# Moving statistics, evacuations and turns among the projections of an attention stage

### What is the reference?

```python
for l in range(DEPTH_2):
    x = x + 0.5 * swiglu(rms_norm_2(x, ffn1_norm[l]), ...)
    h = rms_norm_2(x, mix_norm[l])
    z = h @ w_in[l]
    qa, ka, va, qs, ks_, vs, zg = jnp.split(z, splits, axis=-1)
    qa = rms_norm_2(qa.reshape(B, S, NA_HEADS, NA_HEAD_DIM), na_q_norm[l])
    ka = rms_norm_2(ka.reshape(B, S, NA_HEADS, NA_HEAD_DIM), na_k_norm[l])
    o_na = neighbourhood_attention(qa, ka, va, na_rpb[l])
    qs = rms_norm_2(...); ks_ = rms_norm_2(...)
    o_sw = sliding_window_gqa(qs, ks_, vs, t5_bias, sw_sink[l])
    g = jax.nn.sigmoid((zg + b_gate[l]).astype(jnp.float32)).astype(x.dtype)
    merged = g[:, :, 0] * (o_na @ w_branch_na[l]) + g[:, :, 1] * (o_sw @ w_branch_sw[l])
    x = x + merged @ w_out[l]
    x = x + 0.5 * swiglu(rms_norm_2(x, ffn2_norm[l]), ...)
```

### What does the change do?

Several pieces of work stand in another place of their engine's program. The local transposes follow the next query projection instead of standing between its blocks; the query statistic is taken before the window scores instead of inside the key projection; the window transposes stand ahead of block 6 of the value projection, with the key statistic ahead of block 4 (in the last pair they move from block 6 to block 4 of a gate projection). On ScalarE evac_q and gate_out(0) go ahead of the local copies, and evac_k and gate_out(1) ahead of the fourth group of exponentials. On VectorE a weight split and normed(3) go later. At the start of a layer the query statistic uses bank 6 instead of 4. project_k and project_v wait for roots by their own argument.

```diff
--- before.py
+++ after.py
@@ -1251,7 +1251,7 @@
                 hi(hb + 1, 0)
                 evac_k(hb, n0)
                 hi(hb + 1, 1)
-                root_of(n0 + 1, 4, root[:])
+                root_of(n0 + 1, 6, root[:])
                 root_of(n0 + 2, 0, rs[:])
                 evac_v(4 * l, hb + 1)
                 hi(hb + 2, 0)
@@ -1300,30 +1300,31 @@
                     act.activation(ks_cur[:], ks_dup[:, bass.ds(g, 1), :].rearrange("p a t -> p (a t)"),
                                    ACT.Copy).then_inc(vc_ready, 1)
                     root_of(nq + 2, 0, hidf[:])
-                    turned(J, 0)
-                    turned(J, 1)
-                    evac_odd(J)
-                    hi(pr + 2, 0)
                     if last:
                         act.wait_ge(qk_ready, nq + 1)
                         gate_out(0)
                     else:
                         evac_q(pr + 1, nq + 1)
+                    turned(J, 0)
+                    turned(J, 1)
+                    evac_odd(J)
+                    hi(pr + 2, 0)
+                    if not last:
+                        root_of(nq + 3, 6, root[:])
                     act.wait_ge(pv_mm, 1 + 4 * J + 2)
                     act.activation(rows_of(oh[:, bass.ds(j, 1), :].rearrange("p a t -> p (a t)")), window_order(pb[7][:]),
                                    ACT.Copy).then_inc(o_hi, 1)
-                    if not last:
-                        root_of(nq + 3, 6, root[:])
                     exps(J, j, 2)
-                    exps(J, j, 3)
                     if last:
                         gate_out(1)
                     else:
                         evac_k(pr + 1, nq + 2)
+                    exps(J, j, 3)
+                    if not last:
                         root_of(nq + 4, 0, rs[:])
+                    hi(pr + 2, 1)
                     turned(J, 2)
                     turned(J, 3)
-                    hi(pr + 2, 1)
                     if not last:
                         evac_v(J + 1, pr + 2)
                     hi(pr + 3, 0)
@@ -1941,12 +1942,14 @@
                     pe.wait_ge(vT_ready, 1 + J)
                     proj(pb[6][:], 0, between=between)
 
-                def project_k(pair, between={}):
+                def project_k(pair, nq):
                     chunk(pair, 1)
-                    proj(pb[0][:], 1, between=between)
-
-                def project_v(pair, between={}):
+                    pe.wait_ge(qk_root, nq - 1)
+                    proj(pb[0][:], 1)
+
+                def project_v(pair, nq, between={}):
                     chunk(pair, 0)
+                    pe.wait_ge(qk_root, nq)
                     proj(pb[6][:], 0, between=between)
 
                 def turn_even(J):
@@ -2019,9 +2022,9 @@
 
                 project_q(4 * l, hb)
                 head_stat(n0, sq[:, 0, :], 3)
-                project_k(hb)
-                head_stat(n0 + 1, sq[:, 0, :], 4)
-                project_v(hb + 1, {4: lambda: head_stat(n0 + 2, sq[:, 1, :], 0)})
+                project_k(hb, n0 + 1)
+                head_stat(n0 + 1, sq[:, 0, :], 6)
+                project_v(hb + 1, n0 + 1, {4: lambda: head_stat(n0 + 2, sq[:, 1, :], 0)})
                 pe.wait_ge(vs_ready, l + 1)
                 pe.wait_ge(qk_ready, n0 + 2)
                 both_scores(4 * l, True)
@@ -2042,17 +2045,16 @@
                     pe.wait_ge(qk_root, nq + 1)
                     proj(pb[0][:], 1)
                     turn_even(J)
-
-                    def turn_local():
-                        for u in range(2):
-                            turn(J, u)
-
-                    inside = {4: lambda: head_stat(nq + 2, sq[:, 1, :], 0), 6: turn_local}
+                    window_stat = {4: lambda: head_stat(nq + 2, sq[:, 1, :], 0)}
                     if last:
-                        gate(0, inside)
+                        gate(0, window_stat)
                     else:
-                        project_q(J + 1, pr + 1, inside)
+                        project_q(J + 1, pr + 1, window_stat)
+                    turn(J, 0)
+                    turn(J, 1)
                     turn_odd(J)
+                    if not last:
+                        head_stat(nq + 3, sq[:, 0, :], 6)
                     pe.wait_ge(qk_ready, nq + 2)
                     pe.wait_ge(vc_ready, 2 * (J + 1))
                     pe.wait_ge(pt_ready, 4 * J + 2)
@@ -2063,17 +2065,10 @@
                         pe.wait_ge(qk_root, nq + 2)
                         gate(1)
                         pe.wait_ge(mg_gate, G_EACH * l + 1)
-                        gate(2, {6: lambda: turn_window(J)})
+                        gate(2, {4: lambda: turn_window(J)})
                     else:
-                        pe.wait_ge(qk_root, nq + 2)
-                        project_k(pr + 1, {1: lambda: head_stat(nq + 3, sq[:, 0, :], 6)})
-
-                        def stat_and_turn():
-                            head_stat(nq + 4, sq[:, 1, :], 0)
-                            turn_window(J)
-
-                        pe.wait_ge(qk_root, nq + 3)
-                        project_v(pr + 2, {6: stat_and_turn})
+                        project_k(pr + 1, nq + 3)
+                        project_v(pr + 2, nq + 3, {4: lambda: head_stat(nq + 4, sq[:, 1, :], 0), 6: lambda: turn_window(J)})
                         pe.wait_ge(qk_ready, nq + 4)
                         pe.wait_ge(pt_ready, 4 * J + 4)
                         both_scores(J + 1, True)
@@ -2890,15 +2885,16 @@
                     normed(1)
                     low(pr + 1, 1)
                     qk(nq + 2, stemp[:], hidf[:], sn[:], False).then_inc(qk_ready, 1)
+                    scores(2)
                     low(pr + 2, 0)
-                    scores(2)
                     scores(3)
                     normed(2)
-                    normed(3)
                     dve.wait_ge(o_hi, 2 * J + 1)
                     remainder(j, pb[7][:], True).then_inc(o_lo, 1)
                     if not last:
                         normed_q(nq + 3)
+                    normed(3)
+                    if not last:
                         normed_k(nq + 3)
                     low(pr + 2, 1)
                     if not last:
```

### What did one profiled run look like?

The page is one execution under the profiler, slowest core; times in us unless marked ns, Lnnn a source line. Parts: engine busy times, 40 slices in busy tenths (PEclk is TensorE's granted clock), DMA queues, the critical chain, the costliest instruction groups (busy, mean ns, idle before and its releaser), DMA issues.

```text
span 2831.9 us, 46250 instructions
## 1 busy us (share of the span) xinstructions
PE 2708.5 (96%) x16150; PEld 2333.9 (82%) x16150; DVE 1987.1 (70%) x2869; ACT 1453.7 (51%) x2182; POOL 129.4 (5%) x74
## 2 busy tenths in 40 slices
PE   4989899998999999999999999999999999999999
PEld 3765588886999877888899987999877888899987
DVE  7736389997899565653699957899555664589954
ACT  3344458885555335763455535555335763455532
POOL 2430111100000000000000000000000000000000
PEclk8999889999999999999999999999999999999999
DMA  6730389994232232113323232232223112323222
GB/s 277 274 134 16 125 290 409 405 405 167 93 105 92 97 110 99 59 61 112 104 90 104 89 112 96 90 104 89 97 91 125 60 58 94 121 91 105 90 95 98
DMA packets 95246, 377.60 MB, mean 133 GB/s; under 512 B 10832, under 2 KB 11104, under 8 KB 92896
## 3 DMA queue, kind: packets, MB, share of 16 engines
q1 hardware_dynamic: 89072, 348.69, 34.9%
q0 software_dynamic: 4608, 16.78, 1.5%
q10 hardware_dynamic: 1456, 10.66, 0.9%
HBM read 363.50 MB, written 16.78 MB: 134 GB/s over the span
## 4 chain that ended last, share of the span: by engine, by line
PE 83%; DVE 7%; issue 5%; ACT 4%; POOL 1%; DMA 0%; SPq 0%; ACTq 0%; DVEq 0%; POOLq 0%
PE pb L1395 15%; PE pb L1397 15%; PE pb L1396 15%; PE pb L1797 10%; PE pb L1799 10%; PE pb L1798 10%; PE pb L1981 1%; PE pb L2013 1%; PE pb L1937 1%; ACT SP L1277 1%; DVE hid L2692 1%; POOL w_lo L598 1%; DVE g_wl L2513 1%; PE pb L1665 0%; PE pb L1990 0%
## 5 line engine op out<-in xcount | busy, mean ns | idle before, releaser
L1797 PE MATMUL pb<-bl,g_wh 128*128 128x256 f32 x2464 | 702.1, 285 | 14.7 <-DVE bl L2603 5.8
L1798 PE MATMUL pb<-bh,g_wl 128*128 128x256 f32 x2464 | 698.3, 283 | 0.0
L1799 PE MATMUL pb<-bh,g_wh 128*128 128x256 f32 x2464 | 698.1, 283 | 0.0
L1797 PEld LDWEIGHTS pb<-bl,g_wh 128*128 128x128 f32 x2464 | 473.8, 192 | 20.1 <-issue 8.3
L1798 PEld LDWEIGHTS pb<-bh,g_wl 128*128 128x128 f32 x2464 | 474.0, 192 | 1.6 <-issue 1.4
L1799 PEld LDWEIGHTS pb<-bh,g_wh 128*128 128x128 f32 x2464 | 474.0, 192 | 0.0
L2642 DVE TENSOR_TENSOR w_lo<-raw,w_hi 128x1024 fp32r<-128x1024 f32 x164 | 200.5, 1223 | 199.6 <-ACT w_hi L673 198.8
L1395 PE MATMUL pb<-hl,w_hi 128*128 128x512 f32 (+1 forms) x688 | 285.4, 415 | 32.3 <-DVE hl L2141 17.8
L673 ACT ACTIVATE w_hi<-raw 128x1024 fp32r<-128x1024 f32 x194 | 204.1, 1057 | 187.4 <-PE pb L1397 175.5
L1397 PE MATMUL pb<-hh,w_hi 128*128 128x512 f32 (+1 forms) x688 | 271.1, 394 | 0.0
L1396 PE MATMUL pb<-hh,w_lo 128*128 128x512 f32 (+1 forms) x688 | 271.0, 394 | 0.0
(11 more groups left out here) (453 smaller groups left out, 5547.7 us busy)
## 6 DMA issues: line engine op xcount, KB each, us to landing
raw<-in_wstream SPq DMA_DIRECT2D x220, 512.0 KB, 3.3
m_raw<-in_moe_stream SPq DMA_DIRECT2D x96, 512.0 KB, 5.9
g_own<-in_gu_stream SPq DMA_DIRECT2D x44, 768.0 KB, 4.2
raw<-in_gu_stream SPq DMA_DIRECT2D x44, 768.0 KB, 4.2
m_first<-in_moe_stream SPq DMA_DIRECT2D x48, 512.0 KB, 6.0
hf<-in_moe_stream SPq DMA_DIRECT2D x48, 512.0 KB
ada_ring<-in_ada SPq DMA_DIRECT2D x8, 2048.0 KB, 9.0
g_own<-in_gu_stream SPq DMA_DIRECT2D x44, 256.0 KB, 3.1
```

Of the source, the lines that this page charges most:

```text
L1797: pe.matmul(o, lh, rl, start=first and k == 0, stop=False, skip_group_check=True)
L1798: pe.matmul(o, ll, rh, start=False, stop=False, skip_group_check=True)
L1799: m = pe.matmul(o, lh, rh, start=False, stop=k == 3, skip_group_check=True)
```

### What were the times without the change?

| quantity | before |
|---|---|
| median time of 3 runs | 2833.71 us (2832.72 to 2833.77) |
| profiled execution: own time / span of the trace | 2833.71 us / 2831.9 us |
| mean granted TensorE clock of the profiled execution | 0.983 |
| PE (TensorE matmul) busy | 2708.5 us, 96% |
| PEld (TensorE weight load) busy | 2333.9 us, 82% |
| DVE (VectorE) busy | 1987.1 us, 70% |
| ACT (ScalarE) busy | 1453.7 us, 51% |
| chain that ended last | PE 83%, DVE 7%, issue 5%, ACT 4% |

### Faster or slower?

Run time went up by 0.97%.

The changed kernel takes 2861.74 us (median of 4 runs, 2858.65 to 2867.4) against 2833.74 us before; the ratio is 1.0097, 95% interval 1.0078 to 1.0117. By this ratio it is slower by 0.97%; the medians are 28.0 us apart.

A forecast was written before the change was run, and what follows sets the result against it. TensorE was taken to bound the attention stage, with work only moved. Looped pairs +7 us, last pairs +5 us and layer starts +6 us summed to about +18 us: 2851 us, range 2838 to 2859 us.

The forecast's parts named there:

- TensorE bounds the stage: Attention stage: TensorE busy 39.46 of 40 us, work only moves, so the gain is at most about 0.7 us a pair.
- The local copies end late: Looped pair: four local copies (2.07 us) queue behind evac_q, so TensorE waits 0.6 us before the window scores.
- evac_k ahead of the fourth exponentials: Looped pair, ScalarE: exps(3) ends near 1169.5 instead of 1167.2, so turn_window waits 0.7 us for normed(3).
- Cover: Looped pair, TensorE: only turn_odd and the moved head_stat, about 1.3 us, run while the four local copies finish.
- The wait at the end of a pair: Before the next local scores: shrinks only to about 0.6 us, because six copies remain behind the last transposes.
- A looped pair loses 1.2 us: Sum of the changes in a looped pair: +1.2 us each, six pairs, +7 us.
- The last pair loses 2.3 us: Last pair: gate_out moves ahead, turn_window goes to block 4 while its probabilities come later; +2.3 us, twice, +5 us.
- The layer's start loses 3 us: Layer start: project_k waits for a root (about +0.9 us), project_v for the Q root; +3 us a layer, +6 us.
- The way to the other side: VectorE's earlier window scores hide the late exps(3) and all end waits vanish, giving 2828 us; chance of faster 0.04.

### Why the prediction had the direction right and the size too small

The prediction was 2851 us (2838 to 2859), slower by 17 us; measured was 2861.74 us, slower by 28.0 us; the attention stages of both layers together grew by 26.8 us. The main cause of the loss is that the window probabilities reach TensorE too late: its waits before the window turns (the transposes of these probabilities) grew from 1.1 us to 13.5 us in the two layers, because VectorE's order delays the probabilities and because the turns are reached earlier. With VectorE's order alone put back the kernel took 2852.12 us, 0.52% more than the kernel before; with the first half of a pair alone put back (local turns, local copies and query statistic) 2851.3 us, 0.50% more. The rest are waits for roots at the layer's start, waits for ScalarE's copies before the window scores, and TensorE at half clock behind the longest waits.

- *TensorE bounds the stage and nothing is removed, so at most its small waits can be gained.* Right. It was 39.46 us busy in 40 us before, and in the same 40 us of the trace after, 37.73 us.
- *The local copies end late, 0.6 us of wait before the window scores.* Right, if a little too large: 0.45 us of idle time is recorded in each looped pair of the first layer, 0.54 to 0.74 us in the second, and 1.04 us in the last pair of either layer, and it vanished when the local turns, the copies and the query statistic alone were put back.
- *evac_k ahead of the fourth exponentials makes the window turns wait 0.7 us in a looped pair.* This step, on ScalarE's evacuation of the key projection, is the one that failed: it was mis-sized, and it named only the second of two limits. The wait measured 1.27 us in the first layer and 1.34 to 1.39 us in the second. With VectorE's order alone put back it was 0.47 us; that remainder is evac_k's, since the exponentials then followed it with no idle time. The other 0.8 us came from VectorE, whose new order the sum put at nothing. The first window scores need all score matmuls, so they begin 2.62 us after the first of those, and before the change it was 2.71 us: the 1.23 us weight split had filled a wait there and cost at most 0.09 us. Between the two groups of scores it costs 1.03 us. The remainder and the query ahead of the last normalisation delay it by about 0.5 us more (it began 0.58 us after its exponentials ended, before the change 0.1 us).
- *Cover.* TensorE also reaches the window turns earlier, because the query statistic (0.86 us) no longer stands between them and the window scores. The prediction counted the moved statistic as cover for the local copies and did not say that the window turns lose it. With the local turns, the copies and the query statistic alone put back the wait fell from 1.27 to 0.41 us.
- *The wait at the end of a pair shrinks only to about 0.6 us.* It did not shrink: 0.54 us before and 0.53 to 0.54 us after. Taking the key statistic ahead by two blocks brought nothing here; in the records this wait ends with the copies behind the last transposes.
- *A looped pair loses 1.2 us.* It lost 2.0 us in the first layer and 2.2 to 2.4 us in the second, 12.9 us in six pairs instead of 7. The two waits of a pair of the first layer, 0.45 and 1.27 us, make 1.72 us of it; the other 0.3 us is not recorded as idle time, and its cause stays open.
- *The last pair loses 2.3 us.* It lost 4.33 us. The waits are 1.04 and 2.79 us where they had been 0.55 and 0.45 us, which makes +2.8 us; the other 1.54 us is the half clock behind the longer wait: the 20 transposes there took 3.70 us at a granted clock of 0.50, and 2.16 us before. The prediction had priced waits as idle time alone. With these turns moved back to their old block (the layer's start, the first half of a pair and VectorE's order already put back) the last pair fell from 42.90 to 40.42 us.
- *The layer's start loses 3 us.* It lost 3.41 us in the first layer and 1.84 us in the second, so that the first layer came near 3 by luck. The waits for roots are 0.87 us, as forecast (0.9), and 2.02 us. But before the change the value projection started at 1091.44 us and not near 1090.1 us, as it waited 1.11 us for a weight split (row behind this list). The waits for roots swallow this 1.11 us, which leaves about +1.8 us; the first layer paid 1.6 us of half clock as well, which the prediction had not priced. With the start alone put back it took 15.19 us, as before the change (15.17 us).
- *The way to the other side*, VectorE's chain moving forward and hiding the exponentials: no run shows it; the chain moved back by 1.03 us.

The first product of the value projection at the first layer's start, before the change:

```profile
1091.44 0.50 PE L1395 MATMUL pb<-hl,w_hi 128*128 128x512 f32 x1 [1.11 <-DVE w_lo L2642]
```

The terms measured add up to 12.9 + 8.7 + 5.2 = 26.8 us, where the prediction had 7 + 5 + 6. About 4.7 us of the 26.8 are half clock: 1.54 us in each last pair and 1.6 us at the first layer's start, a term that the prediction put at nothing. The two limits on the fourth exponentials lie close together, evac_k ending 0.25 us ahead of VectorE's release. So undoing one of them alone gives back less than both cost together: with evac_k put back alone these exponentials started no earlier (11.48 us after the window scores began, against 11.49 us), and the kernel got slower, 2873.45 us, since the key statistic then waited 2.4 us for evac_k. With VectorE's order, the first half, the start and the last turns all put back, 0.21% (0.11 to 0.30%) remained, mostly the 0.7 us a looped pair of evac_k's place. That this is evac_k's alone is read from the timeline and was not tried by a run of its own; the key statistic and a weight chunk's high part also kept their new places there, and the wait at the end of a pair was the same 0.54 us.

The Trainium skill, "Perfetto Trace Analysis", § Optimization Strategy, advises to find the gaps on the engine that bounds and to see which semaphore ends them; here the semaphore named VectorE, and that reading put the larger part on the right engine where the prediction had looked at ScalarE. The same page of the Trainium skill, § Optimizing Scalar/DVE Operations, says that these engines can cause bubbles elsewhere without being saturated; this trace agrees, VectorE being 69% busy over the span.

### What carries over to other kernels?

Before moving work within an engine's program, look at what that work hides behind: a 1.23 us split that ran inside a wait cost almost nothing, and the same split between two dependent steps cost 1.03 us on the path. For each producer, find the signal it really waits for, and compare the length of its chain with the work that the bounding engine has left to do meanwhile; moving a piece of that work forward shortens the cover, here by the 0.86 us of the statistic. Price a long wait on TensorE by the matmuls behind it as well as by itself.

### What had not been expected of the hardware

Waits of TensorE of 2.0 to 2.8 us were often followed by a stretch at half clock that cost 1.5 to 1.7 us, and not always. In the changed kernel the granted clock fell behind the 2.02 us wait at the first layer's start (18.58 us) and stayed at 1.00 at the second's (17.03 us). Behind a 2.21 us wait in the last pair it stayed at 1.00 with VectorE's order alone put back, and was 0.69 over 3 us with the layer's start and the first half of a pair put back as well. Behind the waits of 1.27 to 1.39 us before the window turns it stayed at 1.00. Since the same program shows both, this may be part of why the changed kernel's runs spread over 8.8 us; that was not measured apart.
